# Quarter products for the value and gate projections, with the weight sums on GpSimd

**Profile.** One profiled execution on the slowest core, in us unless ns is written; L12 is line 12 of the kernel. 1 busy time (PEld: TensorE's weight loads), 2 busy tenths in 40 slices (PEclk: granted clock), 3 DMA queues, 4 the chain that ended last, 5 costly groups with the idle time before them and its releaser, 6 DMA issues.

```text
span 1259.9 us, 12904 instructions
## 1 busy us (share of the span) xinstructions
PE 1200.0 (95%) x5152; PEld 491.8 (39%) x5152; DVE 299.0 (24%) x707; ACT 221.8 (18%) x397; POOL 3.4 (0%) x11
## 2 busy tenths in 40 slices
PE   8999999999999999999999999998999999999996
PEld 5754555544433333333333333333333333333332
DVE  1345343288511211111211111111111111111112
ACT  3230231201311111111111111111111111111102
POOL 0000000000000000000000000000000000000000
PEclk9999999999999999999999999999999999999999
DMA  9834232346899999999999999999999999999994
GB/s 369 338 118 164 88 133 101 139 192 237 351 390 430 427 428 428 429 429 429 428 429 428 430 427 430 428 428 429 428 429 428 429 428 429 428 429 429 429 427 201
DMA packets 36059, 453.10 MB, mean 360 GB/s; under 512 B 5472, under 2 KB 5856, under 8 KB 8896
## 3 DMA queue, kind: packets, MB, share of 16 engines
q1 hardware_dynamic: 32976, 449.10, 84.9%
q10 hardware_dynamic: 2912, 3.24, 0.8%
q0 software_dynamic: 144, 0.39, 0.1%
HBM read 451.67 MB, written 1.05 MB: 359 GB/s over the span
## 4 chain that ended last, share of the span: by engine, by line
PE 64%; DMA 33%; DVE 1%; ACT 1%; issue 1%; SPq 0%; DVEq 0%; ACTq 0%
DMA ring<-in_w_gate_up 20%; PE bank L1140 16%; PE bank L1169 12%; PE bank L815 8%; PE bank L803 7%; DMA late<-in_w_gate_up 7%; DMA queries<-in_w_gate_up 7%; PE bank L987 5%; PE bank L1090 3%; PE bank L1071 3%; PE bank L835 2%; PE bank L1099 2%; PE bank L1082 1%; PE bank L797 1%; PE bank L1159 1%; PE bank L1062 1%
## 5 line engine op out<-in xcount | busy, mean ns | idle before, releaser
L1140 PE MATMUL bank<-ring,mem_lt 128*64 128x512 f32 x1248 | 278.2, 594 | 23.0 <-DMA ring<-in_w_gate_up 22.4
L1662 DVE TENSOR_SCALAR early<-bank 128x512 f32<-128x512 f32 x32 | 22.1, 692 | 694.4 <-PE bank L1140 694.4
L1140 PEld LDWEIGHTS bank<-ring,mem_lt 128*64 128x64 f32 x1248 | 87.6, 137 | 207.8 <-issue 161.7
L1169 PE MATMUL bank<-ring,roped 128*64 128x512 f32 x608 | 135.7, 595 | 0.7 <-ACT roped L746 0.7
L815 PE MATMUL bank<-ring,late 128*128 128x512 f32 (+1 forms) x256 | 101.1, 546 | 0.0
L742 ACT ACTIVATE roped<-early 128x512 f32<-128x512 f32 x32 | 20.2, 630 | 448.8 <-DVE early L1662 448.8
L1169 PEld LDWEIGHTS bank<-ring,roped 128*64 128x64 f32 x608 | 42.0, 137 | 79.0 <-issue 76.0
L1090 PE MATMUL bank<-rot_b,misc 64*128 64x512 f32 x264 | 65.6, 615 | 0.7 <-ACT rot_b L752 0.7
L815 PEld LDWEIGHTS bank<-ring,late 128*128 128x128 f32 x256 | 47.3, 190 | 41.8 <-issue 38.3
L1071 PE MATMUL bank<-mem_v,misc 128*64 128x512 f32 x256 | 60.4, 592 | 0.0
L803 PE MATMUL bank<-ring,late 128*128 128x512 f32 x128 | 56.2, 593 | 0.0
(11 more groups left out here) (227 smaller groups left out, 1033.5 us busy)
## 6 DMA issues: line engine op xcount, KB each, us to landing
ring<-in_w_gate_up SPq DMA_DIRECT2D x78, 2048.0 KB, 40.2
ring<-in_w_down SPq DMA_DIRECT2D x38, 2048.0 KB, 43.1
early<-in_w_gate_up SPq DMA_DIRECT2D x13, 2048.0 KB, 40.2
late<-in_w_gate_up SPq DMA_DIRECT2D x13, 2048.0 KB, 41.7
mem_kv<-in_w_gate_up SPq DMA_DIRECT2D x12, 2048.0 KB, 40.2
queries<-in_w_gate_up SPq DMA_DIRECT2D x12, 2048.0 KB, 41.7
ring<-in_w_in SPq DMA_DIRECT2D x10, 2048.0 KB, 7.9
mem_kv<-in_w_down SPq DMA_DIRECT2D x7, 2048.0 KB, 43.1
```

What stands on the lines that cost most here:

```text
L1140: ins = nc.tensor.matmul((BG, BL)[n // 2][SLOTS * (n % 2):SLOTS * (n % 2 + 1), :], lhs, w[:, a + n * COLS:a + (n + 1) * COLS], start=False ...
L1169: ins = nc.tensor.matmul(BY[SLOTS * n:SLOTS * (n + 1), :], ACT_T[:, k, SLOTS * h:SLOTS * (h + 1)], w[:, a:a + COLS], start=(h == 0 and k = ...
L1662: nc.vector.tensor_scalar(GC, BG[:, :], SWIGLU_LIMIT, None, ALU.min).then_inc(clipped, 1)
```

**Old kernel.**

| | us |
|---|---|
| median of 3 runs | 1262.58 |
| the profiled execution's own time | 1261.69 |
| its span in the trace | 1259.9 |
| PE busy | 1200.0 (95%) |
| DVE busy | 299.0 (24%) |
| ACT busy | 221.8 (18%) |
| POOL busy | 3.4 (0%) |
| chain that ended last | PE 64%, DMA 33%, DVE 1%, ACT 1% |
| PE idle, waiting for expert weights (L1140), of all places | 36.5 |

**Reference program.**

```python
h = rms_norm(x, norm_attn_g)
c_q, c_kv, k_r, qkv, q_idx, k_idx, w_idx, gate_cols = split_cols(h @ w_in)
y_a = mla_attention(c_q, c_kv, k_r, ...) @ w_o_mla        # 8 heads
y_b = dsa_attention(qkv, q_idx, k_idx, w_idx, ...) @ w_o_dsa   # 8 heads, top 64 keys
g = sigmoid(gate_cols + b_gate).reshape(B, S, 2, D)
x = x + (g[:, :, 0] * y_a + g[:, :, 1] * y_b) @ w_out
hn = rms_norm(x, norm_ffn_g)
x = x + moe_ffn(hn, ...)       # 32 experts, top 4, clamped SwiGLU
return rms_norm(x, norm_final_g)
```

**Change tried.** The values (`v`) and the two gate blocks (`ga`, `gb`) also become seven quarter products, placed one or two per attention step from step 1 to step 18. GpSimd makes the weight sums of all six blocks, 24 instead of the 12 that VectorE made. The scratch for them gets memory of its own, so that the place `early` can be loaded first among the ten. Since a quarter product mixes rows of both halves of the tokens, the scale of the norm is no longer applied after the product: two small matrix products (`rb`) spread the scales over the partitions, and VectorE multiplies the whole `HT` by them before the queries and keys; the loads of the expert biases move from GpSimd's queue to ScalarE's.

```diff
-    READER.update({f"qkv{c}": (f"qk{c}1" if c < 4 else f"v{c - 4}1") for c in range(6)})
-    READER.update({f"gate{c}": f"gate{c}1" for c in range(4)})
-    READER.update({f"{u}{c}": f"{n}P{(4, 7)[c]}" for u, n in (("oa", "ya"), ("ob", "yb"), ("wo", "xo")) for c in range(2)})
+    READER.update({f"qkv{c}": f"qk{c}1" for c in range(4)})
+    BLOCKS = {"v": ("qkv4", "qkv5"), "ga": ("gate0", "gate1"), "gb": ("gate2", "gate3"), "ya": ("oa0", "oa1"),
+              "yb": ("ob0", "ob1"), "xo": ("wo0", "wo1")}
+    READER.update({u: f"{n}P{p}" for n, units in BLOCKS.items() for u, p in zip(units, (4, 7))})
...
-    ORDER = freed[0:4] + [GATES, QUERIES, EARLY] + freed[4:] + [LATE]
+    ORDER = [EARLY] + freed[0:4] + [GATES, QUERIES] + freed[4:] + [LATE]
...
-    BETWEEN = {1 + 2 * n: ("v", n // T, n % T) for n in range(2 * T)}
-    BETWEEN.update({HEADS + 3 + n: ("gate", n // T, n % T) for n in range(4 * T)})
+    BETWEEN = {s: [("v", p)] for s, p in enumerate((1, 2, 6, 5, 3, 7, 4), 1)}
+    for s, n, ps_ in ((8, "ga", (1,)), (9, "ga", (2,)), (10, "ga", (6,)), (11, "ga", (5,)), (12, "ga", (3,)),
+                      (13, "ga", (7, 4)), (14, "gb", (1, 2)), (15, "gb", (6,)), (16, "gb", (5,)), (17, "gb", (3,)),
+                      (18, "gb", (7, 4))):
+        BETWEEN[s] = [(n, p) for p in ps_]
...
+        w_sum_mem = sb("w_sum_mem", 2 * 4 * COLS)
...
-        WT = [early[:, 0:half], early[:, half:2 * half]]
+        WT = [w_sum_mem[:, 0:half], w_sum_mem[:, half:2 * half]]
...
+        AS_H = sums_at({1: roped[:, COLS:2 * COLS], 2: roped[:, 2 * COLS:3 * COLS], 3: rot_a[:, :], 4: rot_b[:, :]})
+        AS_O = sums_at({1: pads[:, 0:COLS], 2: krT[:, :], 3: wide("cos_d"), 4: rot_b[:, :]})
+        SUMS = {n: AS_H if n in ("v", "ga", "gb") else AS_O for n in BLOCKS}
...
-                    wait_full(sp, "xoP5")
-                    sp.wait_ge(w_sums, 12)
+                    wait_sb(sp, f"o{NH - 1}")
...
+            def w_sum(b, n):
+                m = list(BLOCKS).index(b)
+                for u in BLOCKS[b]:
+                    pool.wait_ge(unit_loaded[UNIT[u][0]], UNIT[u][1])
+                B11, B12, B21, B22 = quarters(b)
+                if n < 3 and m:
+                    wait_full(pool, f"{list(BLOCKS)[m - 1]}P{(5, 6)[n - 1]}")
+                if n == 4:
+                    wait_full(pool, f"{b}P1")
+                dst, one, two = {1: (WT[0], B12, B11), 2: (WT[1], B22, WT[0]), 3: (B12, B22, B12), 4: (B11, B21, WT[1])}[n]
+                nc.gpsimd.tensor_tensor(dst, one, two, ALU.subtract).then_inc(w_sums, 1)
+                pool.wait_ge(w_sums, 4 * m + n)
+            for b in BLOCKS:
+                for n in (1, 2, 3, 4):
+                    if (b, n) == ("yb", 3):
+                        wait_sb(pool, "yaP2")
+                        nc.gpsimd.memset(PG[:, :, :, :], 0.0).then_inc(zeroed, 1)
+                        nc.gpsimd.memset(Y_0, 0.0).then_inc(zeroed, 1)
+                    w_sum(b, n)
...
-                if BETWEEN.get(s - 1, " ")[0] == "v":
-                    _, c, t = BETWEEN[s - 1]
-                    evacuate(f"v{c}{t}", VD[:, t, c * COLS:(c + 1) * COLS], ps(f"v{c}{t}")[:, :], att_scale(t))
-                if s == HEADS + 2:
+                if s == 2:
+                    evacuate("vP1", V_P1S, ps("vP1")[:, :])
...
+            pe.wait_ge(diag_ready, 1)
+            o = claim("rb")
+            for t in range(T):
+                last = nc.tensor.matmul(o[:, tok(t)], const("ones"), roped[:, tok(t)], start=True, stop=True)
+            last.then_inc(full("rb"), 1)
...
+            pe.wait_ge(h_scaled, 1)
...
+            def quarter(n, p, parts=(range(4),), between={}):
+                m, a, sums = list(BLOCKS).index(n), SOURCE[n], SUMS[n]
+                B11, B12, B21, B22 = quarters(n)
+                lhs, rhs, w_n, a_n = {1: (a[:, 0:4, tok(0)], B11, 0, 0), 2: (a[:, 4:8, tok(0)], B21, 0, 0),
+                                      6: (sums[2], WT[1], 2, 2), 5: (sums[1], WT[0], 2, 2), 3: (sums[4], B22, 2, 3),
+                                      7: (sums[3], B12, 3, 4), 4: (a[:, 4:8, tok(1)], B11, 4, 4)}[p]
+                if p == 1:
+                    for u in BLOCKS[n]:
+                        arrived(u)
+                if w_n:
+                    pe.wait_ge(w_sums, 4 * m + w_n)
+                    pe.wait_ge(a_sums, A_DONE[n] + a_n)
+                w = rhs.rearrange("p (k n) -> p k n", k=4)
+                for part, ks in enumerate(parts):
+                    between.get(part, lambda: None)()
+                    if part == 0:
+                        o = claim(f"{n}P{p}")
+                    for k in ks:
+                        last = nc.tensor.matmul(o[:, :], lhs[:, k, :], w[:, k, :], start=(k == 0), stop=(k == 3))
+                last.then_inc(full(f"{n}P{p}"), 1)
...
-                for begun in (s, s - 1):
-                    kind, c, t = BETWEEN.get(begun, (None, 0, 0))
-                    if kind == "v":
-                        half = s - begun
-                        one("v", f"qkv{4 + c}", c, t, HT, ks=range(4 * half, 4 * half + 4))
-                    elif kind == "gate" and begun == s:
-                        one("gate", f"gate{c}", c, t, HT)
+                for n, p in BETWEEN.get(s, []):
+                    quarter(n, p)
...
+            for t in range(T):
+                ins = nc.vector.tensor_scalar(roped[:, tok(t)], ident, rstd[:, N_ATT + t:N_ATT + t + 1], None, ALU.mult)
+            ins.then_inc(diag_ready, 1)
...
+            nc.vector.tensor_tensor(HT, HT, ps("rb")[:, 0:SEQ].unsqueeze(1).to_broadcast([P, KD, SEQ]), ALU.mult)\
+                .then_inc(h_scaled, 1)
...
-                nc.vector.tensor_tensor(dst, one, two, ALU.subtract).then_inc(w_sums, 1)
-                dve.wait_ge(w_sums, 4 * m + n)
...
+            def last_of(n, rows, w):
+                take(H_UW, f"{n}P7", H_UW, last=False)
+                take(rows(1, 1), f"{n}P7", w)
...
+                if s == 0:
+                    wait_full(dve, "qkT%d%d" % QK[-2])
+                    for n in (1, 2, 4):
+                        a_sum("v", n)
+                elif s == 1:
+                    a_sum("v", 3)
+                elif s == 3:
+                    wait_sb(dve, "vP1")
+                    take(v_rows(0, 0), "vP2", V_P1S)
+                elif s == 4:
+                    take(H_UW, "vP6", V_P1S)
+                elif s == 5:
+                    take(V_WW, "vP5", H_UW)
+                elif s == 6:
+                    take(v_rows(0, 1), "vP3", V_WW)
+                elif s == 7:
+                    last_of("v", v_rows, V_WW)
+                elif s == 8:
+                    take(v_rows(1, 0), "vP4", H_UW)
+                elif s == 10:
+                    first_of_gate(0)
+                    take(g_rows(0, 0, 0), "gaP2", H_UW)
...
-                if s in BETWEEN and BETWEEN[s][0] == "gate":
-                    _, c, t = BETWEEN[s]
-                    n = f"gate{c}{t}"
-                    dve.wait_ge(gate_bias_in, 64)
-                    wait_full(dve, n)
-                    nc.vector.scalar_tensor_tensor(G[:, t, c * COLS:(c + 1) * COLS], ps(n)[:, :],
-                                                   rstd[:, N_ATT + t:N_ATT + t + 1], gate_bias[c],
-                                                   ALU.mult, ALU.add).then_inc(emptied(n), 1)
...
+                block_sums(s)
+            last_of("gb", lambda t, c: g_rows(1, t, c), G_WW)
+            take(g_rows(1, 1, 0), "gbP4", H_UW)
+            for n in (1, 2):
+                a_sum("ya", n)
...
-            w_sum(0, 1)
-            w_sum(0, 2)
-            w_sum(0, 3)
-            w_sum(0, 4)
```

More of the change, by code:

```diff
@@ L115, in hybrid_block_kernel @@
     EARLY, GATES, QUERIES, LATE = RING, RING + 1, RING + 2, RING + 3
-    ORDER = freed[0:4] + [GATES, QUERIES, EARLY] + freed[4:] + [LATE]
+    ORDER = [EARLY] + freed[0:4] + [GATES, QUERIES] + freed[4:] + [LATE]
     tiles = [f"lat{c}{t}" for t in range(T) for c in range(2)]
-    tiles += ["idx00", "idx01", "idx10"] + [f"{n}{t}" for t in range(T) for n in ("cqT", "ckvT")] + ["idx11"]
+    tiles += ["idx00", "idx01", "idx10"] + [f"{n}{t}" for t in range(T) for n in ("cqT", "ckvT")] + ["idx11", "rb"]
     tiles += [f"qn{g}" for g in range(4)] + [f"qr{t}" for t in range(T)] + [f"kn{g}" for g in range(4)]
@@ L143, in hybrid_block_kernel @@
         tiles += [f"pT{s - 2}"] * (2 <= s < NH + 2) + [f"o{s - 3}"] * (s >= 3)
-        if s in BETWEEN:
-            tiles.append("%s%d%d" % BETWEEN[s])
+        tiles += ["%sP%d" % f for f in BETWEEN.get(s, [])]
     tiles += [f"yaP{n}" for n in (1, 2, 6, 5, 3, 7, 4)]
@@ L258, in hybrid_block_kernel, with sums_at, quarters @@
         half = 4 * COLS
-        WT = [early[:, 0:half], early[:, half:2 * half]]
+        WT = [w_sum_mem[:, 0:half], w_sum_mem[:, half:2 * half]]
         def wide(at):
             return cst[:, CONST[at][0]:CONST[at][0] + COLS]
```

(179 more changed lines are left out.)

**Estimate beforehand.** TensorE bounds the front, DMA the expert loop. Products -10.3, scales +0.4, merging and filled steps -1.5, waits for sums and adds +1: -10.4, so 1252.2 us; predicted 1252.0, range 1248.5 to 1257.

**After the run.** Slower: a run takes 1.9% more time than it did.

The changed kernel takes 1286.52 us (median of 4 runs, 1285.23 to 1287.15) against 1262.64 us of the kernel before beside it: a ratio of 1.0188, 95% interval 1.0173 to 1.0202. It is slower by about 24 us, where 10 us less were forecast.

What follows compares the result with a forecast made beforehand.

Steps and rivals of the forecast that it cites:

- it keeps up while a sum stays under 6 us: GpSimd's four sums per block of seven quarters fit within TensorE's 24.1 us; a sum was put at 4 to 5 us.
- The opposite case: Last three blocks: sums of 8 us beside VectorE's traffic make GpSimd the pace, 32 us each, 1276 us; slower got 0.07.
- The term for the merging: Late in the front, VectorE loses 12 sums of 2.29 us, taking about 1 us of waits off the branches' merging.
- 10 us forecast for the quarter products: Values and two gate blocks: 4 of 32 matrix products leave each, 12 in all, saving 10.3 us.
- the scales: Spreading the scales adds two products of 128 columns on TensorE, estimated at 0.4 us.
- the end moved with the start of the expert loop: Expert loop: DMA sets that stretch and its saturated stream waits for the first expert's products, so the end follows the start.
- loading one place of the stream earlier: Expert loop's load stream: loading one place earlier gives nothing of its own.

**Why the forecast was wrong.**

**The main cause: VectorE stands still beside GpSimd.** The forecast asked only whether GpSimd would be quick enough and found its sums cheap, off the critical path. They were: 4.6 us each, where 4 to 5 had been guessed from a memset, and GpSimd mostly waited. But while a sum ran, any VectorE arithmetic that started then with two operands in SBUF, or that scaled from SBUF to SBUF, stood still until the sum ended: additions of 0.69 us took up to 4.88 us, two scalings of the softmax 2.46 us instead of 0.55, seven multiply-adds of the indexer's scores took 16.1 us instead of 3.6. TensorE waited for VectorE up to 10.8 us at a time. With the 24 sums cut to 64 columns the kernel took 1257.67 us instead of 1286.52, with each sum in eight pieces of 256 columns 1258.58, with the sums on VectorE 1257.38 us; with only the 12 old sums moved to GpSimd and no new quarter product, the kernel before rose from 1262.91 to 1270.77 us. So the products gained about 5 us and the move to GpSimd cost about 29.

**The step that failed** was "it keeps up while a sum stays under 6 us", as the only condition on GpSimd: what the sums do to VectorE meanwhile was put at nothing, and it cost about 29 us. The opposite case in the forecast named VectorE's traffic, but as something that might slow GpSimd to 8 us and make GpSimd the pace; its 1276 us lies nearer to the measured 1286.52 than the forecast of 1252.0, but by luck, as a sum took 4.6 us and TensorE's long waits were for VectorE. The interference ran mainly the other way: a GpSimd sum grew at most from 4.51 to 4.88 us, an addition on VectorE sevenfold. The Trainium skill, GPSIMD Engine Reference, section 1 (Specifications), lists the SBUF interfaces as shared with VectorE, with contention for VectorE instructions in a 2-port perf mode or with two SBUF inputs. The trace agrees on the two inputs: beside the same GpSimd sum `rot_a<-rot_a,mem_kv` (two operands in SBUF) took 4.15 us and `rot_a<-bank,early` (one in PSUM) 0.69 us. The Trainium skill, GPSIMD Engine Reference, section 3.1, gives 4,497 ns for a `tensor_tensor` addition of 2,048 float32 columns on GpSimd; the subtractions here took 4,576 to 4,654 ns as the means of their four groups.

**The term for the merging had the wrong sign.** Taking 12 sums of 2.29 us off VectorE was to save about 1 us of waits before the branches are merged. With the sums on VectorE TensorE waits there for 0.7 us at most; with them on GpSimd, 10.8 us. VectorE's load was no bottleneck; the engine on which the sums run was.

**The clock was left out.** Waits cost twice: at the end of the longest one, from 310 to 315 us of the trace, the granted clock was 0.50 of full (1.2 GHz), and the first products after waits took 6.8 us more in all than at full clock. The forecast took full clock throughout, as the kernel before had it; in the changed kernel it was still 1.00 from 220 to 300 us, where TensorE did not wait.

**A second, smaller miss: the gate biases and a PSUM bank.** Of the 10 us forecast for the quarter products, about 5 came. The sum had no term for what the adds of the gate quarters wait for. The steps that were to be filled now run a quarter product early, and need the gate biases sooner; these landed after 12.2 us instead of 5.8, behind two loads of 2,048 KB that are now issued just ahead of them. TensorE waited 5.4 us, and 2.0 more went to the slow clock. With the two loads held back the biases landed in 4.0 to 4.2 us and the wait was 2.7 us: on the changed kernel that gave 3 us (1283.58), and with GpSimd's sums in pieces as well the kernel took 1256.35 us, its profiled execution 1253.26. The 2.7 us that stay are the quarter products' own: one of them needs the PSUM bank of an earlier one, and VectorE empties it only behind the step's softmax.

**What held:** twelve products of 0.86 us left, the scales cost 0.3 us of TensorE where 0.4 was said, and the end moved with the start of the expert loop. From that start to the end of the span it is 916.5 us before and 916.4 after, and 914.9 to 916.4 us in all six experiments, with loop starts from 335.6 to 365.1 us. So loading one place of the stream earlier shortened the loop by no more than 0.1 us in the changed kernel, as was said; no run tested it alone.

**What to carry to other kernels.**

An idle engine is not free to use: before work moves to GpSimd, list which VectorE instructions run at the same time, and whether they read two operands from SBUF or scale from SBUF to SBUF, for each of them can be held until the GpSimd instruction under way ends. If the work must run there, short instructions keep the hold short: eight pieces of 256 columns instead of 2,048 gave back 28 us of 29 here. And a schedule that needs something a step earlier needs its loads earlier too; look at what is issued ahead of the small ones.

**What the runs showed of the hardware.**

- VectorE is held at most to the end of the GpSimd instruction under way: additions of 0.69 us took up to 4.88 us beside sums of 4.5 to 4.9 us, and about 1.10 us beside pieces of 0.85 us. An addition that had begun before the sum was not held (0.69 us at 302.01 us, the sum from 302.19 us on). Additions with a PSUM operand were not held either (0.69 us inside a sum), nor were the copies from PSUM (0.42 us) or the reductions over one operand (0.41 us at most).
- The same sum costs GpSimd more in pieces: eight of 0.78 to 0.85 us, 6.2 to 6.8 us against 4.6. The whole kernel was still 28 us faster.
- Four loads of 256 KB took 11 to 12 us to land just behind two of 2,048 KB, 5.0 to 5.8 us when one such load had been issued 4 us ahead of them, and 3.2 to 4.2 us without them.
